# A hybrid attention and recurrent block on eight cores: the recurrent heads with their scans, PSUM banks and orders rewritten

## The chip, the cores and the metric

The kernel runs on the 8 cores of one Trainium2 chip. Each core computes one of 8 batch elements by itself; the cores share no data. The metric is the device time of the slowest core in microseconds (us). TensorE is PE in the rows, VectorE DVE, ScalarE ACT, GpSimd POOL and SyncE SP.

## What is computed

Two layers act on a stream of 2048 tokens by 1024 features with a context of 256 tokens ahead of it. The even layer has four heads of differential attention and four recurrent heads (HGRN2), run forwards and backwards; the odd layer is a gated MLP and a short convolution. The change is in the recurrent heads:

```python
def hgrn_gates(f_raw, lb):
    f = lb + (1.0 - lb) * jax.nn.sigmoid(f_raw.astype(jnp.float32))
    return 1.0 - f, jnp.log(f)

    def step(S, inp):            # chunks of 64 tokens
        qb, kb, vb, gb = inp
        G = jnp.cumsum(gb, axis=2)
        diff = G[:, :, :, None, :] - G[:, :, None, :, :]
        decay = jnp.exp(jnp.where(mask, diff, -jnp.inf))
        A = jnp.einsum('bhtk,bhsk,bhtsk->bhts', qb, kb, decay)
        o = jnp.einsum('bhts,bhsv->bhtv', A, vb) + jnp.einsum('bhtk,bhkv->bhtv', qb * jnp.exp(G), S)
        G_last = G[:, :, -1:, :]
        S_new = jnp.exp(G_last[:, :, 0, :])[..., None] * S + jnp.einsum('bhsk,bhsv->bhkv', kb * jnp.exp(G_last - G), vb)
```

The output of a head goes through an RMS norm, is multiplied by its SiLU gate, and joins the attention output for one projection.

## The kernel before

Everything is written by hand for five engines, each with its own in-order program and semaphores between them. The stages are: projections, attention (to about 478 us in the trace), recurrent heads (`*_hgrn`, to 836 us), the joint where the next stage's weights arrive, the MLP part (`*_tail`) and the convolution (`*_conv`).

The recurrent stage works in 20 **pairs**, five for each head. Pair p of a head holds forward block p and backward block (5 - p) % 5. Block 0 is the context (256 tokens), blocks 1 to 4 have 512 tokens. So the pair p = 0 is short. A software pipeline runs over **steps** s = 0, 1, ...; in step s the decay gates of pair s are computed, the exponentials of pair s - 1, and the state updates of a pair one behind. The table `HGRN_STEP` fixes the order of the kinds of work in a step on each engine. The kinds, with the lines of the profile:

- f: two projections (L777 q, L769 f) into PSUM banks 0 and 1. ScalarE then makes the sigmoid from Exp (L892), Ln (L896) and Exp (L900), and the log decay with Ln (L907).
- scan: VectorE sums the log decay inside chunks of 64 tokens, forwards L1051 and backwards L1053. Mask, data and result all lie in SBUF.
- mid: seven small VectorE operations (L981 to L992) form what rebases a sum from the chunk's end to its middle. GpSimd subtracts the middle (L1094).
- E: ScalarE takes two exponentials for each direction (L924 with the sign plus, L925 minus) and the small factors m (L918).
- kg (GpSimd L1102) and qg (VectorE L1033) are keys and queries times those exponentials. T is the transpose of kg (PE L786, copied by ScalarE L881). A is the score of a block (PE L796) and its triangular mask (VectorE L1001).
- U: the state updates. PE L816 makes the products, VectorE adds them up one chunk after the other (L1020), GpSimd scales four states at a time (Smid, L1120).
- O, SS, fin: the output of a block (PE L829, L835), its square (ScalarE L941), the sum of squares (PE L855), Ln and Exp of it (ScalarE L947, L949), and the products (VectorE L1058, GpSimd L1108).
- v and gate: the value projection (L749, copied by ScalarE L868) and the SiLU gates (L758, L872).
- ada: 16 pieces of the later modulation vectors, a 512 KB load each (L129), two small products (PE L843) and an addition on VectorE (L1038). wo: the output weights times a gate, on VectorE (L1062).

A PSUM bank has a count of how often it was filled and read. A writer waits for `free` (all earlier readers) and a reader for `full`. `stage_end` makes all engines wait for one another between attention and the first f.

## Time and profile before

| What | us |
|---|---|
| Median of three runs (lowest to highest) | 1193.18 (1192.44 to 1195.61) |
| Profiled execution, slowest core | 1192.8 |
| All eight cores in it | 1186.7 to 1192.8 |
| Attention's last score is evaluated | 478.2 |
| Scans of step 0, 5 and 19 end | 520.6, 594.0, 794.3 |
| First product of the MLP stage | 835.9 |

The profile is of one execution on the slowest core. Times in the rows count from its first instruction. The granted clock is TensorE's, as a share of 2.4 GHz. In groups, the idle time ahead of an operation is put down to what released it last.

### The profile page before, as it was taken

Reading aid. Unit: us, or ns where it says so; the run is one execution under the profiler, and the core shown is the slowest. Engines: PE = TensorE matmul, PEld = TensorE weight load, DVE = VectorE, ACT = ScalarE, POOL = GpSimd, SP = SyncE. Lnnn points to the kernel's source line nnn. Section 1 sums busy time; section 2 is a strip of 40 time slices with the busy share of each in tenths; the row PEclk is TensorE's granted clock in tenths of the full one; section 3 lists DMA queues with packets and bytes.
Section 4 is the critical chain, followed back from the end, with each engine's and each line's share of the span. In section 5 each row is a group of like instructions: output and inputs, shape, how many; then the busy total and the mean of one; then the engine's idle time right before and its main releaser. Section 6 shows DMA issues by size and latency. Waiting matters only on the chain.

```text
span 1192.8 us, 21809 instructions; the slowest of 8 cores (1186.7 to 1192.8 us)
## 1 busy us (share of the span) xinstructions
PE 1004.8 (84%) x7453; PEld 529.0 (44%) x7453; DVE 688.1 (58%) x1500; ACT 684.5 (57%) x985; POOL 504.4 (42%) x475
## 2 busy tenths in 40 slices
PE   1589999999999999998785765734799997899998
PEld 0244554555565556444343343422344443344443
DVE  3359896244334433225979989896476664255343
ACT  1056666999999999368777585852234443222200
POOL 2279995111111111124857766685345453123100
PEclk9899999999999999998798796966799998899999
DMA  9971210400000000244241411157933324420168
GB/s 206 156 161 54 72 36 1 72 2 1 2 16 2 2 2 2 54 54 54 37 63 19 63 19 19 20 109 169 236 102 106 110 90 106 71 71 19 71 212 281
DMA packets 44797, 87.64 MB, mean 73 GB/s; under 512 B 4848, under 2 KB 29584, under 8 KB 43536
## 3 DMA queue, kind: packets, MB, share of 16 engines
q0 software_dynamic: 26544, 29.36, 17.0%
q1 hardware_dynamic: 18144, 56.89, 15.3%
q8 instruction: 60, 0.98, 0.3%
q14 instruction: 49, 0.40, 0.1%
HBM read 98.81 MB, written 16.79 MB: 97 GB/s over the span
## 4 chain that ended last, share of the span: by engine, by line
PE 63%; DVE 14%; issue 9%; DMA 5%; ACT 5%; POOL 3%; DVEq 1%; another core or an unknown queue 0%; ACTq 0%; POOLq 0%; SPq 0%
PE psum L477 13%; PE psum L1414 9%; PE psum L441 8%; PE psum L1249 6%; PE psum L1423 5%; DMA arena<-ada_w 3%; PE psum L777 3%; PE psum L749 2%; PE psum L285 2%; PE psum L288 2%; PE psum L758 2%; DVE arena L1020 2%; DMA arena<-x 2%; PE psum L299 2%; PE psum L293 2%
## 5 line engine op out<-in xcount | busy, mean ns | idle before, releaser
L492 ACT ACTIVATE arena<-psum 128x1024 bf16<-128x1024 f32 x288 | 266.2, 1108 | 7.9 <-PE psum L477 7.9
L477 PE MATMUL psum<-arena 128*128 128x129 bf16 x2304 | 184.1, 222 | 8.2 <-DVE arena L510 6.0
L477 PEld LDWEIGHTS psum<-arena 128*128 128x128 bf16 x2304 | 131.7, 98 | 77.0 <-issue 62.0
L441 PE MATMUL psum<-arena 64*128 64x512 bf16 x576 | 112.5, 388 | 2.0 <-DVE arena L364 1.2
L1414 PE MATMUL psum<-arena 128*128 128x512 bf16 x512 | 112.9, 384 | 0.0
L548 POOL TENSOR_TENSOR arena<-arena 128x4 f32<-128x4 f32 x16 | 16.1, 1008 | 218.4 <-DVE arena L532 218.4
L1120 POOL TENSOR_TENSOR arena<-arena 128x512 bf16<-128x512 f32 x64 | 87.4, 1385 | 29.4 <-DVE arena L1020 29.4
L1249 PE MATMUL psum<-arena 128*128 128x512 bf16 x384 | 87.9, 386 | 0.0
L1414 PEld LDWEIGHTS psum<-arena 128*128 128x128 bf16 x512 | 50.6, 99 | 61.8 <-issue 2.8
L1020 DVE SCALAR_TENSOR_TENSOR arena<-arena,psum 128x128 f32<-128x128 f32 x272 | 73.3, 339 | 7.9 <-PE psum L816 4.5
L816 PE MATMUL psum<-arena 64*128 64x128 bf16 x288 | 18.0, 256 | 69.2 <-DVE arena L1020 59.0
L769 PE MATMUL psum<-arena 128*128 128x512 bf16 (+1 forms) x320 | 72.6, 386 | 1.4 <-ACTq L109 1.4
L1222 PE MATMUL psum<-arena 128*128 128x512 bf16 x256 | 61.4, 396 | 4.8 <-POOL arena L1108 4.8
L1509 POOL TENSOR_TENSOR arena<-arena 128x512 bf16<-128x512 f32 x16 | 26.1, 1629 | 92.8 <-DVE arena L1481 92.8
L390 POOL TENSOR_TENSOR arena<-arena 128x1024 bf16<-128x1024 f32 x18 | 42.4, 2356 | 39.3 <-DVE arena L340 39.1
L1102 POOL TENSOR_TENSOR arena<-arena 128x512 bf16<-128x512 f32 (+1 forms) x40 | 48.2, 1218 | 25.4 <-ACT arena L925 16.9
L510 DVE COPY arena<-psum 128x390 f32<-128x390 f32 (+1 forms) x48 | 21.9, 512 | 63.2 <-PE psum L477 63.2
L538 DVE COPY arena<-psum 128x512 bf16<-128x512 bf16 x16 | 6.8, 425 | 89.1 <-PE psum L452 89.1
L1249 PEld LDWEIGHTS psum<-arena 128*128 128x128 bf16 x384 | 37.6, 99 | 43.3 <-issue 3.1
L1283 ACT ACTIVATE arena<-arena 128x1024 bf16<-128x1024 f32 x16 | 16.9, 1058 | 68.0 <-DVE arena L1321 68.0
L1423 PE MATMUL psum<-arena 128*128 128x512 bf16 x256 | 55.4, 379 | 0.0
L402 POOL TENSOR_TENSOR arena<-arena 128x16 f32<-128x16 f32 (+1 forms) x18 | 50.0, 2775 | 12.6 <-DVE arena L357 12.6
(189 smaller groups left out, 1987.7 us busy)
## 6 DMA issues: line engine op xcount, KB each, us to landing
arena<-x SPq DMA_DIRECT2D x32, 512.0 KB, 4.6
out<-arena SPq DMA_DIRECT2D x32, 512.0 KB, 5.2
arena<-ada_w POOLq DMA_DIRECT2D x16, 512.0 KB, 5.8
arena<-out SPq DMA_DIRECT2D x16, 512.0 KB, 5.7
arena<-ada_w POOLq DMA_DIRECT2D x4, 1024.0 KB, 31.7
arena<-even_w_A POOLq DMA_DIRECT2D x4, 1024.0 KB, 57.6
arena<-even_w_out SPq DMA_DIRECT2D x8, 512.0 KB, 6.5
arena<-odd_w_D POOLq DMA_DIRECT2D x4, 1024.0 KB, 13.2
```

Source lines behind the costliest of these rows:

```text
L402: pool.tensor_tensor(out=k.qrs[t % 2][:, lo:16], in0=k.qss[t % 2][:, lo:16], in1=k.mh[:, lo:16], op=ALU.pow).then_inc(s["qrs"], 1)
L441: mm = pe.matmul(k.bank(3 + 2 * (g % 2) + m), lhsT=k.qkT[rows, 4 + b // 4, j * 128:(j + 1) * 128], rhs=k.qkT[rows, b // 4, q0:q0 + 512], s ...
L477: mm = pe.matmul(acc_of(k, m, t)[:, 0:129], lhsT=k.Et[g % 3][:, m * 512 + t * 128:m * 512 + (t + 1) * 128], rhs=k.vaug[:, j, b // 4, 0:129 ...
L492: e = act.activation(out=k.Et[g % 3], in_=k.psum[:, 3 + 2 * (g % 2):5 + 2 * (g % 2), :].rearrange("p b n -> p (b n)"), func=AF.Exp)
L769: mm = pe.matmul(k.bank(u.bank)[:, 0:nt], lhsT=k.wB[h % 2][:, 1 + d, c, :], rhs=k.hT[:, c, t0:t0 + nt], start=(c == 0), stop=(c == 7))
L1020: dve.scalar_tensor_tensor(out=k.Vin[d][:, cn % 8, :], in0=k.Vin[d][:, c % 8, :], scalar=k.m[d][:, c:c + 1], in1=pu, op0=ALU.mult, op1=ALU ...
L1102: pool.tensor_tensor(out=k.kg[d][:, 0:nt], in0=k.sig[par][d][:, 0:nt], in1=k.lf[par][d][:, 1:1 + nt], op=ALU.mult).then_inc(s["kg"], 1)
L1120: pool.tensor_tensor(out=k.Smid[d][:, c0 - 4:c0, :], in0=k.Vin[d][:, c0 % 8:c0 % 8 + 4, :], in1=k.m[d][:, c0:c0 + 4].unsqueeze(2).to_broad ...
L1222: mm = pe.matmul(k.bank(u.bank), lhsT=k.yT[:, c, t * 128:(t + 1) * 128], rhs=k.o_wo[c][:, n * 512:(n + 1) * 512], start=(c == 0), stop=(c ...
L1249: mm = pe.matmul(k.bank(u.bank), lhsT=k.h1[:, c, i * 128:(i + 1) * 128], rhs=k.wC[:, g, c, :], start=(c == 0), stop=(c == 7))
L1414: mm = pe.matmul(k.bank(u.bank), lhsT=k.wD[j][:, g, c, :], rhs=k.h1[:, c, b * 512:(b + 1) * 512], start=(c == 0), stop=(c == 7))
L1423: mm = pe.matmul(k.bank(u.bank), lhsT=k.yT[:, c, i * 128:(i + 1) * 128], rhs=k.o_wo[c][:, n * 512:(n + 1) * 512], start=(c == 0), stop=(c ...
```

## The change

It rewrites the recurrent stage and keeps its mathematics.

1. **Scans.** The mask now restarts a sum behind the middle of each chunk (`smask[:, 32::64] = 0`), not at its start, and sums run across chunk borders. A value at a chunk's middle is then the decay from middle to middle, so the seven operations of mid are gone. One operation of ScalarE (`M`, L959) takes their exponentials for both directions, and a second (L963, "joint") that of the border between two pairs. GpSimd subtracts the middle from 32 or 33 of the 64 columns only.
2. **PSUM homes.** ScalarE writes the log decay into PSUM banks 0 and 1, where the scans read it, and the plus exponential into banks 2 and 3, where qg reads it. A has banks 2 and 3 after that.
3. **One bank for the rest.** T, q, ada, mods and SS take the one of banks 6 and 7 that does not hold the step's output O. The modulation pieces (ada) are copied by ScalarE instead of VectorE, in steps 4 to 17 in place of 1 to 17.
4. **One output a step** in steps 6 to 9 of each head's cycle (`outputs_of`), where before two came in one step and two in the next. SS closes the PE's step, its Ln and Exp (`SS_prev`) come in the next step.
5. **Orders.** In each step VectorE does the masks A of the pair before ahead of its first state updates. All 16 gates stand ahead of the loop, all 18 v inside steps 0 to 3, copied by VectorE. `stage_end` is gone; the tiles are laid out anew so that loads and constants come earlier.
6. **Joint.** The tiles of x, `bc1` and the MLP constants are loaded ahead of the last five pieces of the output weights, and ahead of the last output.

```diff
 HGRN_STEP = {
-    "pe": (("v", 0), ("gate", 0), ("f", 0), ("T", 0), ("ada", 0), ("U0", 0), ("q", 0), ("A", 0), ("mods", 0), ("O", 0), ("U1", 0), ("SS", 0)),
...
+    "pe": ("O_early", "U0", "f", "U1", "v", "O_late", "q0", "T", "A", "q1", "ada", "mods", "SS"),
+    "act": ("M", "SS_prev", "E0", "f0", "E1", "f1", "ln", "lf", "O", "q0", "T", "q1", "ada", "mods"),
+    "dve": ("mods", "A_prev", "U0", "qg", "fin_prev", "U1", "v", "scan", "wo"),
+    "pool": ("load", "sub", "kg", "U0", "fin_prev", "U1", "ada"),
 }
...
+    def free_bank(self):
+        return 6 if self.n_out == 0 else 6 + (self.n_out - 1) % 2
...
         elif what == "T":
-            self.of["T", a] = bk.take(2)
+            self.of["T", a] = bk.take(self.free_bank())
...
+        elif what in ("q", "ada", "mods"):
+            self.of[what, a, i] = bk.take(self.free_bank())
         elif what == "O":
-            self.of["O", a, i] = bk.take((6, 7)[self.n_out % 2])
+            self.of["O", a, i] = bk.take(7 - self.n_out % 2)
...
         elif what == "SS":
-            self.of["SS", a, i] = bk.take((2, 3)[self.of["n", a, i] % 2])
+            self.of["SS", a, i] = bk.take(self.free_bank() if a < 3 else self.of["n", a, i] % 2)
...
+def act_decays(k, of, a, d):
...
+    act.activation(out=k.Em[d][:, 0:nt], in_=H, func=AF.Exp, scale=-sa, bias=k.lbv[:, 3, d, h:h + 1]).then_inc(s["Em"], 1)
+    if p:
...
+        act.activation(out=k.bank(u.bank), in_=H, func=AF.Exp, scale=sa).then_inc(s["Ep"], 1)
...
+            act.activation(out=k.mt[a % 4][:, 0:16].rearrange("p (d c) -> p d c", d=2)[:, :, 0:nch].unsqueeze(3), in_=mids, func=AF.Exp).then_inc(s["mid"], 1)
...
-                dve.tensor_tensor(out=k.qg[h % 2][d][:, (b - 1) * 512:b * 512], in0=k.qf[:, (b - 1) * 512:b * 512], in1=k.G[d], op=ALU.mult).then_inc(s["qg"], 1)
+                dve.tensor_tensor(out=k.qg[h % 2][d][:, (b - 1) * 512:b * 512], in0=k.qf[:, (b - 1) * 512:b * 512], in1=k.bank(2 + d), op=ALU.mult).then_inc(s["qg"], 1)
...
+                dve.tensor_tensor_scan(out=k.Hb[par][:, d, 1:1 + nt], data0=k.smask[:, 0:nt], data1=k.bank(d)[:, 0:nt], initial=first, op0=ALU.mult, op1=ALU.add).then_inc(s["G"], 1)
```

What stands on the engines shows it best. VectorE, a full step in the middle of the stage, before (L981 to L992 is mid):

```order
L981 TENSOR_TENSOR arena<-arena 128x8
L982 COPY arena<-arena 128x8
L985 TENSOR_TENSOR arena<-arena 128x8
L988 TENSOR_TENSOR arena<-arena 128x8
L989 TENSOR_TENSOR arena<-arena 128x8
L992 TENSOR_TENSOR arena<-arena 128x8
L1038 TENSOR_TENSOR arena<-psum,arena 128x2
L1020 SCALAR_TENSOR_TENSOR arena<-arena,psum 128x128 x8
L1001 TENSOR_TENSOR arena<-psum,arena 128x512 x2
L1033 TENSOR_TENSOR arena<-arena 128x512 x2
L1051 SCALAR_TENSOR_TENSOR arena<-arena 128x512
L1053 SCALAR_TENSOR_TENSOR arena<-arena 128x512
```

and now (L1021 is the mask of A, L1041 the state update, L1054 qg, L1081 the output's product, L1076 the scans):

```order
L1021 TENSOR_TENSOR arena<-psum,arena 128x512 x2
L1041 SCALAR_TENSOR_TENSOR arena<-arena,psum 128x128 x8
L1054 TENSOR_TENSOR arena<-arena,psum 128x512 x2
L1081 SCALAR_TENSOR_TENSOR arena<-psum,arena 128x512
L1041 SCALAR_TENSOR_TENSOR arena<-arena,psum 128x128 x8
L1076 SCALAR_TENSOR_TENSOR arena<-arena,psum 128x512 x2
```

The small operations and the piece of ada are gone, and qg and the scans now name PSUM as a source.

ScalarE, a full step without q, now (L959 and L963 are M and joint, L995 and L997 SS_prev, L901 and L905 the two exponentials, L890, L938, L942 and L949 the gate, L989 the square, L927 the copy of T, L980 that of ada):

```order
L959 ACTIVATE arena<-arena 128x16
L963 ACTIVATE arena<-arena 128x1
L995 ACTIVATE arena<-psum,arena 128x512
L997 ACTIVATE arena<-arena 128x512
L901 ACTIVATE arena<-arena 128x512
L905 ACTIVATE psum<-arena 128x512
L890 ACTIVATE arena<-psum 128x512
L901 ACTIVATE arena<-arena 128x512
L905 ACTIVATE psum<-arena 128x512
L890 ACTIVATE arena<-psum 128x512
L938 ACTIVATE arena<-arena 128x512 x2
L942 ACTIVATE arena<-arena 128x512 x2
L949 ACTIVATE psum<-arena 128x512 x2
L989 ACTIVATE arena<-psum 128x512
L927 COPY arena<-psum 128x1024
L980 COPY arena<-psum 128x2
```

The copies of T and of ada stand at the end of the step, behind the whole gate; before, the copy of T opened it.

PE, the same step, now (L855 and L861 are O, L842 is U, L794 f, L811 T, L822 A, L869 ada, L882 SS):

```order
L855 MATMUL psum<-arena 128x128 x8
L861 MATMUL psum<-arena 128x64 x16
L842 MATMUL psum<-arena 128x128 x8
L794 MATMUL psum<-arena 128x512 x16
L842 MATMUL psum<-arena 128x128 x8
L811 MATMUL psum<-arena 128x128 x8
L822 MATMUL psum<-arena 128x128 x8
L869 MATMUL psum<-arena 128x1 x16
L882 MATMUL psum<-arena 128x512
```

SS is the last of the step, behind ada, and the next step opens with O in steps 3 and 4 of a head's cycle; in the other steps O stands behind U.

## Rows read from the trace of the kernel before

**Rows 1.** Stretches: us; busy us (count) of PE, PEld, DVE, ACT, POOL; clock; DMA; GB/s:

```profile
660.00:740.00 80.00, 53.84 (x435) 29.37 (x436) 73.17 (x146) 50.13 (x94) 54.39 (x50) 0.81 0.27 37
...
808.00:836.00 28.00, 12.64 (x120) 7.87 (x119) 16.80 (x27) 7.57 (x12) 14.32 (x10) 0.68 0.74 172
```

**Rows 2.** VectorE in time: scans of steps 5 and 19, updates; start, us:

```profile
592.52 1.46 DVE L1053 TENSOR_TENSOR_SCAN arena<-arena 128x256 f32<-128x256 f32 x1
593.90 2.12 DVE L1020 SCALAR_TENSOR_TENSOR arena<-arena,psum 128x128 f32<-128x128 f32 x8
...
792.27 1.99 DVE L1053 TENSOR_TENSOR_SCAN arena<-arena 128x512 f32<-128x512 f32 x1
```

**Rows 3.** Groups of VectorE from 520 to 836 us; busy us, mean ns, idle before:

```profile
L1033 DVE TENSOR_TENSOR arena<-arena 128x512 bf16<-128x512 f32 x32 | 46.2, 1471 | 5.2 <-ACT arena L924 5.2
...
L1001 DVE TENSOR_TENSOR arena<-psum,arena 128x512 bf16<-128x512 f32 x32 | 20.5, 682 | 4.6 <-PE psum L796 4.6
...
L985 DVE TENSOR_TENSOR arena<-arena 128x8 f32<-128x8 f32 (+1 forms) x20 | 18.3, 913 | 0.0
```

**Rows 4.** Single lines: duration in ns, min/median/max:

```profile
L1053 DVE TENSOR_TENSOR_SCAN arena<-arena x20: 666/1725/1995, 519.9 to 792.3; 128x512 f32<-128x512 f32 x16, 128x256 f32<-128x256 f32 x4
```

```profile
L985 DVE TENSOR_TENSOR arena<-arena x20: 156/1017/1136, 520.9 to 796.7; 128x8 f32<-128x8 f32 x16, 128x4 f32<-128x4 f32 x4
```

```profile
L1120 POOL TENSOR_TENSOR arena<-arena x64: 1032/1054/4418, 563.5 to 817.4; 128x512 bf16<-128x512 f32 x64
```

**Rows 5.** All engines in time, 736 to 768 us; start, us, [idle before, releaser]:

```profile
740.44 1.01 ACT L881 COPY arena<-psum 128x1024 bf16<-128x1024 bf16 x1 [5.21 <-PE psum L786]
...
741.35 1.10 ACT L892 ACTIVATE arena<-psum 128x512 f32<-128x512 f32 x2
...
741.81 0.40 PE L816 MATMUL psum<-arena 64*128 64x128 bf16 x8 [0.80 <-ACT arena L881]
...
742.15 3.63 PE L777 MATMUL psum<-arena 128*128 128x512 bf16 x16
...
743.54 1.16 ACT L900 ACTIVATE arena<-arena 128x512 f32<-128x512 f32 x2
...
750.59 0.54 PE L843 MATMUL psum<-arena 128*128 128x1 bf16 x16 [0.26 <-DMA arena<-ada_w]
...
753.13 5.00 PE L777 MATMUL psum<-arena 128*128 128x512 bf16 x16
...
756.36 0.63 ACT L924 ACTIVATE arena<-arena 128x512 f32<-128x512 f32 x1 [0.74 <-POOL arena L1094]
...
757.51 0.62 ACT L924 ACTIVATE arena<-arena 128x512 f32<-128x512 f32 x1
...
757.96 0.61 PE L829 MATMUL psum<-arena 128*128 128x128 bf16 x8
...
758.41 0.63 PE L835 MATMUL psum<-arena 128*128 128x64 bf16 x16
...
759.93 2.01 PE L855 MATMUL psum<-arena 128*128 128x512 f32 x4
...
761.54 1.54 ACT L907 ACTIVATE arena<-arena 128x512 f32<-128x512 f32 x2
...
762.97 0.70 ACT L947 ACTIVATE arena<-psum,arena 128x512 f32<-128x512 f32 x1
```

**Rows 6.** One stretch of one microsecond, columns as in rows 1:

```profile
754.00:755.00 1.00, 1.00 (x4) 0.41 (x3) 0.79 (x5) 0.37 (x1) 0.41 (x1) 0.50 0.00 0
```

**Rows 7.** The chain that ended last, in time, at the joint; start, us:

```profile
835.89 6.27 PE psum L1222 x16
843.02 13.85 DMA arena<-x
```

**Rows 8.** DMA issues: KB each, median us to landing:

```profile
arena<-even_w_out SPq DMA_DIRECT2D x8, 512.0 KB, 6.5
...
arena<-odd_w_C POOLq DMA_DIRECT2D x1, 3072.0 KB, 23.4
```

567 lines of the change are left out of this document (288 added, 279 removed).

## The prediction, written before the change ran

> **What bounds the kernel now.** I read the table of stages first, since the averages of the whole span say nothing about the recurrent stage. Between 660 and 740 us VectorE is busy for 73.17 of 80 us, while PE has 53.84, ScalarE 50.13 and GpSimd 54.39, at a mean granted clock of 0.81 [rows 1]. VectorE bounds the loop. Its pace comes from the ends of its scans: step 5 ends at 592.52 + 1.46 = 594.0, step 19 at 792.27 + 1.99 = 794.3 [rows 2]. That is 200.3 us for 14 steps, 14.3 us a step. The groups then show what VectorE spends [rows 3]: qg takes 1471 ns, while the mask of A, of the same size but with one source in PSUM, takes 682. An operation on 8 columns (L985) takes 913 ns in the mean. The single lines say why [rows 4]: the same operation takes 156 ns at best and 1017 in the median, a scan 666 to 1995, and GpSimd's scaling of states 1032 to 4418. VectorE's operations with two sources in SBUF and GpSimd's stretch one another.
>
> The Trainium skill (SBUF — State Buffer, Who interferes with whom) says that a VectorE instruction with two SBUF inputs contends with a GpSimd instruction that reads SBUF, and one with a single SBUF input does not. The trace agrees, by 1471 against 682 ns.
>
> **What the change takes off VectorE.** Mid is seven operations a step; its largest group alone is 18.3 us, idle not counted [rows 3]. Qg with its source in PSUM should take what the mask takes, so 32 x (1.47 - 0.68) = 25 us less. The scans get a PSUM source too. No row has a scan from PSUM; it is bounded by the best scan of 256 columns, 0.67 us and so some 1.25 for 512, and by today's worst, 1.99 [rows 4]. I take 1.25, as the masks and updates with one SBUF source are steady. VectorE's full step is then masks 1.3, updates 2 x 2.12 (eight at once [rows 2]), qg 1.3, fin 0.7, scans 2.5: 10.1 us. GpSimd gains as well: its scaling falls to about 1.03 us each. VectorE stops being the bound. The question is what is late next.
>
> **What is late next: a chain through one PSUM bank.** I follow a full step of the new order at the durations of rows 5. T, q, ada and SS all use the bank that does not hold the step's output, so PE may write each only when ScalarE has read the one ahead. ScalarE reads T and ada at the end of its step, behind the whole gate. SS closes PE's step, and the next O needs the bank that SS held. From ScalarE's copy of ada on, step 3 or 4 of a head goes:
> - 0.3 to PE (L881 ends at 741.45, PE goes on at 741.81), SS 1.0 (2.01 for two outputs): 1.3
> - to ScalarE 0.15, Ln 0.7: 0.85
> - to PE 0.2, O 0.9 (757.96 to 759.04, less the overlap of two outputs): 1.1
> - U 0.4, first half of f 1.75 (3.63 for both): 2.15
> - to ScalarE 0.2, Exp 0.55: 0.75
> - the second exponentials 1.15 (756.36 to 757.51), Exp 0.55: 1.7
> - Ln, Ln, Exp, Exp 2.4 (to 744.70, six such operations from 741.35 on take 3.35)
> - log decay 1.5, square 0.6 (like L924), copy of T 1.0: 3.1
> - to PE 0.3, ada 0.54, to ScalarE 0.15, its copy 0.2: 1.2
> The sum is 14.5 us [rows 5]. M, the Exp of SS_prev and the first pair of exponentials (2.2 us) hide behind SS, O, U and f. VectorE's scans end 1 us before M could start, GpSimd's work 1 to 2 us, so neither is late.
>
> The other steps by the same rows: step 2 has no O ahead of f (-1.1) but a q, whose copy (0.6) stands between the square and T, so that T's transposes (0.5, eight products like O's first, and two hand-overs of 0.2) no longer hide: 14.1 to 14.3. Step 0 has a short gate (-1.7 and -0.5 on ScalarE) and two q in the chain q, T, q, ada; the second q adds 1.75 on PE, two hand-overs and a copy: 14.7. Step 1 has neither SS_prev nor the plus exponentials and comes to 11.9. Steps 6 to 19 are three times 1 to 4 (54.9 us) and twice 0 (29.4): 194.1; two steps hold a second ada, 1 us each. Step 5 leaves 5 us between its last scan and the next M (q, T, q, ada). The distance that was 200.3 is 194.1 + 5 = 199 to 201: no gain, though VectorE lost a quarter of its work.
>
> **The clock.** PE works 52% of such a step, against 67% now. Its work ends with A, and only ada comes in the 4 us before SS. In the rows, the granted clock falls to 0.50 after such gaps [rows 6], and the same 16 products of f take 5.00 instead of 3.63 us [rows 5]. What comes first after the gap is now on the chain: SS (+0.9) and, half the time, O and U (+1.1). Nothing bounds this better than those two values, 0 and 2.3 us a step. I take 1.2, as in the rows the clock comes back in the middle of a stretch of PE's work: 14 x 1.2 = 17 us. So the distance is 217 us, +16.
>
> **The head of the stage.** 16 gates, then 5 v inside step 0, replace 13 v and 4 gates: 28 us of products from 478 on, at full clock. `stage_end` and seven reloads of ScalarE's tables go. But 18 v follow in steps 0 to 3, in steps 2 and 3 through bank 7 alone, each waiting for VectorE's copy (1.75 + 0.65 + two hand-overs, 2.8 us each). Step by step I get PE at 506 at the first f, then scans at 519, 536, 554, 574, 585 and 593, against 594.0 now [rows 2]. With 2 us for the clock in steps 3 to 5: +1.
>
> **Drain and joint.** From the last scan to the first product of the MLP stage it is 835.9 - 794.3 = 41.6 us now [rows 2, 7]. The new chain without waiting for loads: masks and updates of the last pairs to 20 us, two outputs, and the last two outputs behind them through two banks, 33 us; at the 0.68 clock of that stretch [rows 1] some 37. But the order of loads works against it. The 3 MB of odd_w_C takes 23.4 us, each piece of even_w_out 6.5 [rows 8], and five pieces now stand behind 2.6 MB of x, `bc1` and constants. By these rates the pieces 3 to 5 land at 34 us, and VectorE has their products (wo) ahead of the last outputs' fin. That gives 47. I take 43 (+1.4). In return the first tiles no longer wait for x: the 13.85 us wait of [rows 7] shrinks to what other work hides, -6.7 (22.3 us to the steady state of the MLP stage now, 15.6 by its own operations).
>
> **Sum.** +1 + 16 + 1.4 - 6.7 = +11.7 us on the profiled 1192.8, which is 1204.5. The median of the runs is 0.4 above the profiled span: **1205 us**.
>
> **Rivals.**
> 1. *The clock holds.* The chain binds, but PE keeps its full clock, as U, f and O lie closer together than I count. Then the 17 us, the 2 of the head and some 3 of the drain go: 1183. For it: PE's 0.40 us for U after 0.80 us idle, at full clock [rows 5]. Against it: the mean of 0.81 today with more work [rows 1]. It decides above a mean clock of 0.93 between 600 and 800 us.
> 2. *The chain is hidden, and the busiest engine sets the pace.* If hand-overs are shorter or ScalarE writes faster to PSUM, the bound is ScalarE's own work, 11.4 us in a full step with q and 50.8 in five steps. With the idle share of VectorE now (80 / 73.17) it is 11.1 us a step. 14 x (14.3 - 11.1) = 45 us less in the loop, the drain at 47: -45 + 5 - 7 - 1 = -48, or 1145. For it: all engines have 20% and more idle in my chain. Against it: the order is in the program, and every link is an in-order engine.
> 3. *The clock stays low.* The drain shows that it can stay near half for long (0.68 in the mean) [rows 1]. With all 2.3 us and one more on q and f, 14 x 1.5 = 21 more: 1226.
>
> The Trainium skill (Perfetto Trace Analysis, Identifying the Most-Contended Engine) says to optimize the engine with the highest occupancy first. By that rule the change comes out like rival 2, at 1145; VectorE's 73.17 of 80 us agrees with it about today, and says nothing of the chain.
>
> That the scans stay at 1.5 to 2.0 us is possible as the mask is still in SBUF; it costs nothing up to the 1 us of slack, then 0.5 us a step, inside the range.
>
> **Chances.** A measurement of this kernel can tell a change from none at about 0.3%, or 3.6 us. Forecast 0.45, with its own range of 1192 to 1216; rival 1 0.22; rival 2 0.18; rival 3 0.15. Faster: rival 2 and most of rival 1, 0.35. Same: the lower edge of the forecast and the upper of rival 1, 0.12. Slower: the rest, 0.53. The range must take in half of rivals 2 and 3 each: 1150 to 1228.
>
> **What the profile will show.** Right, if VectorE's idle share in the loop is over 25%, qg and scans have narrow spreads (0.65 and 1.25 us), ScalarE waits each step for T, ada, SS and the first f with PE as releaser, and PE's U, O and SS wait for ScalarE. The step is then 14.5 to 16 us. Wrong, if a full step is under 13 us, or if VectorE is still over 85% busy. The drain is right if VectorE waits for even_w_out ahead of a fin.

## The result and the profile after

The changed kernel takes 1221.51 us in the median (1220.17 to 1224.73, four runs), beside 1193.18 for the kernel before in the same comparison: a ratio of 1.024, interval 1.022 to 1.026. It is slower by about 28 us. All ratios and medians here and below leave out the runs in which the cores of one half of the chip showed a lower granted clock than the others and took longer. The kernel before gave 1191.9 to 1196.0 us in the different comparisons, so the ratios are the better number.

By stretches, as the mean over the eight cores of the profiled execution (worked out from each core's scans and first product of the MLP; lowest and highest core in brackets; "forecast" and the last numbers are differences to before):

| Stretch | before | forecast | after |
|---|---|---|---|
| To the end of the scans of step 5 | 594.3 (590.9 to 596.6) | +1 | 595.2 (592.8 to 599.6), +0.9 |
| From there to the scans of step 19 (14 steps) | 199.5 (197.5 to 200.3) | +16 | 217.0 (212.7 to 221.6), +17.5 |
| Last scan to first product of the MLP | 41.6 (40.8 to 42.1) | +1.4 | 49.0 (46.2 to 51.4), +7.4 |
| From there to the end | 354.6 (353.5 to 356.9) | -6.7 | 352.4 (351.5 to 353.9), -2.2 |

That is +23.8 us in the mean span. The time is that of the slowest core, which lies 2.9 us above the mean before and 5.4 above it after, since the cores now differ more in the loop: +26.3 between the two spans. The rows below are of that slowest core.

The table of stages after, to be read beside [rows 1]:

```profile
core 7: us, PE busy (x) PEld busy (x) DVE busy (x) ACT busy (x) POOL busy (x), PEclk, DMA share, GB/s
660.00:740.00 80.00, 55.63 (x465) 28.98 (x462) 43.89 (x107) 50.46 (x97) 45.49 (x49) 0.79 0.38 50
808.00:836.00 28.00, 13.97 (x109) 7.55 (x107) 22.66 (x47) 13.40 (x23) 18.97 (x17) 0.62 0.66 135
```

VectorE fell from 73.17 to 43.89 us of 80, the fullest engine is busy for 55.63 of 80, and still a step takes longer. The groups of the recurrent stage after, to be read beside [rows 3, 4]:

```profile
L1136 POOL TENSOR_TENSOR arena<-arena 128x512 bf16<-128x512 f32 x64 | 67.0, 1072 | 4.9 <-DVE arena L1041 4.9
L1076 DVE TENSOR_TENSOR_SCAN arena<-arena,psum 128x512 f32<-128x512 f32 x32 | 39.2, 1267 | 14.0 <-ACT psum L949 14.0
L1054 DVE TENSOR_TENSOR arena<-arena,psum 128x512 bf16<-128x512 f32 x32 | 21.9, 684 | 22.5 <-ACT psum L905 22.3
L1021 DVE TENSOR_TENSOR arena<-psum,arena 128x512 bf16<-128x512 f32 x32 | 20.9, 679 | 31.4 <-PE psum L861 30.8 <-PE psum L822 0.5
L890 ACT ACTIVATE arena<-psum 128x512 f32<-128x512 f32 x32 | 19.0, 594 | 32.2 <-PE psum L794 31.8
L927 ACT COPY arena<-psum 128x1024 bf16<-128x1024 bf16 x16 | 16.1, 1006 | 19.7 <-PE psum L811 19.7
L995 ACT ACTIVATE arena<-psum,arena 128x512 f32<-128x512 f32 x16 | 11.0, 685 | 18.6 <-PE psum L882 18.6
L976 ACT COPY arena<-psum 128x512 f32<-128x512 f32 x16 | 9.3, 580 | 31.9 <-PE psum L802 31.9
L869 PE MATMUL psum<-arena 128*128 128x1 bf16 x256 | 8.9, 164 | 24.8 <-ACT arena L927 21.6 <-ACT arena L976 2.5 <-ACT arena L980 0.8
```

The sizes came out as forecast: qg 684 ns, scans 1267, GpSimd's scaling 1072. But now ScalarE waits for PE and PE for ScalarE: for f 31.8 us, for T 19.7, for SS 18.6 and for q 31.9 on one side, ahead of ada 21.6 on the other. Step 18 on PE shows the links in order of time (L802 q, L811 T, L822 A, L869 ada, L882 SS, L855 and L861 the output, L842 updates, L794 f):

```profile
783.83 0.61 PE L811 MATMUL psum<-arena 128*128 128x128 bf16 x8 [1.90 <-ACT arena L976]
785.79 0.57 PE L869 MATMUL psum<-arena 128*128 128x1 bf16 x16 [0.91 <-ACT arena L927]
786.76 2.04 PE L882 MATMUL psum<-arena 128*128 128x512 f32 x2 [0.40 <-ACT arena L980]
789.73 1.01 PE L855 MATMUL psum<-arena 128*128 128x128 bf16 x8 [0.93 <-ACT arena L995]
790.54 1.06 PE L861 MATMUL psum<-arena 128*128 128x64 bf16 x16
791.53 0.61 PE L842 MATMUL psum<-arena 64*128 64x128 bf16 x8
792.07 5.51 PE L794 MATMUL psum<-arena 128*128 128x512 bf16 x16
```

Each of the first four waits for ScalarE to read the bank ahead, and from SS on the products run at half clock: SS 2.04 us, and f 5.51 where [rows 5] has 3.63 (the first nine of its 16 products are slow). By step, counted from scan end to scan end, a head takes 14.9, 14.5, 18.0, 16.8 and 12.3 us for steps 1, 2, 3, 4 and 0 in the mean of the cores. The granted clock moves with it inside a step. Two windows in steps 2 and 3 of the third head:

```profile
core 7: us, PE busy (x) PEld busy (x) DVE busy (x) ACT busy (x) POOL busy (x), PEclk, DMA share, GB/s
700.00:708.00 8.00, 4.32 (x63) 2.83 (x60) 4.49 (x5) 6.24 (x11) 2.05 (x2) 0.95 0.00 1
708.00:716.00 8.00, 6.79 (x40) 3.45 (x41) 2.61 (x9) 3.08 (x7) 3.42 (x4) 0.50 0.52 68
```

The drain, VectorE after the last scan (L1085 the output weights times their gate, L1081 fin):

```profile
840.03 1.64 DVE L1041 SCALAR_TENSOR_TENSOR arena<-arena,psum 128x128 f32<-128x128 f32 x6 [1.03 <-PE psum L842]
853.57 3.73 DVE L1085 TENSOR_TENSOR arena<-arena 128x1024 bf16<-128x1024 f32 x3 [11.90 <-DMA arena<-even_w_out]
857.21 1.41 DVE L1081 SCALAR_TENSOR_TENSOR arena<-psum,arena 128x512 f32<-128x512 f32 x2
```

and the chain that ended last has that load as its longest piece of the stretch:

```profile
831.85 21.63 DMA arena<-even_w_out
```

At the joint of the kernel before, [rows 7] show such a piece too: 13.85 us are the time of a load of x. The wait for it on VectorE was shorter:

```profile
857.03 1.29 DVE L1321 TENSOR_TENSOR arena<-psum,arena 128x512 f32<-128x512 f32 x2 [2.76 <-DMA arena<-x]
```

### The profile page after: what moved, and what is told of

Same layout as the page of the kernel before. It is cut to its first block, busy times and chain, and to the rows that moved or that the text cites. A ratio compares the mean times of both kernels' runs of the same rounds, so it can differ in the third digit from the quotient of the medians.

```text
span 1219.1 us, 21680 instructions; the slowest of 8 cores (1207.5 to 1219.1 us)
## 1 busy us (share of the span) xinstructions
PE 1023.7 (84%) x7453; PEld 531.0 (44%) x7453; DVE 624.8 (51%) x1379; ACT 665.0 (55%) x967; POOL 466.3 (38%) x475
## 3 DMA queue, kind: packets, MB, share of 16 engines
q1 hardware_dynamic: 18144, 56.89, 14.4%
## 4 chain that ended last, share of the span: by engine, by line
PE 67%; ACT 9%; issue 8%; DVE 7%; DMA 6%; POOL 3%; another core or an unknown queue 0%; ACTq 0%; DVEq 0%; POOLq 0%; SPq 0%
PE psum L464 13%; PE psum L1428 9%; PE psum L428 7%; PE psum L1263 6%; PE psum L1437 5%; PE psum L794 4%; DMA arena<-ada_w 3%; PE psum L772 3%; PE psum L782 2%; PE psum L272 2%; PE psum L275 2%; PE psum L882 2%; PE psum L286 2%; PE psum L280 2%; DMA arena<-even_w_out 2%
## 5 line engine op out<-in xcount | busy, mean ns | idle before, releaser
L464 PEld LDWEIGHTS psum<-arena 128*128 128x128 bf16 x2304 | 130.8, 98 | 76.6 <-issue 61.6
L552 POOL TENSOR_TENSOR arena<-arena 128x4 f32<-128x4 f32 x16 | 16.1, 1008 | 216.9 <-DVE arena L521 216.9
L1041 DVE SCALAR_TENSOR_TENSOR arena<-arena,psum 128x128 f32<-128x128 f32 x272 | 73.7, 341 | 30.0 <-PE psum L842 19.3
L1263 PE MATMUL psum<-arena 128*128 128x512 bf16 x384 | 88.0, 387 | 0.0
L794 PE MATMUL psum<-arena 128*128 128x512 bf16 (+1 forms) x320 | 82.2, 422 | 0.0
L1428 PEld LDWEIGHTS psum<-arena 128*128 128x128 bf16 x512 | 50.7, 99 | 61.8 <-issue 2.9
L1136 POOL TENSOR_TENSOR arena<-arena 128x512 bf16<-128x512 f32 x64 | 67.0, 1072 | 4.9 <-DVE arena L1041 4.9
L1523 POOL TENSOR_TENSOR arena<-arena 128x512 bf16<-128x512 f32 x16 | 26.1, 1628 | 92.8 <-DVE arena L1495 92.8
L1263 PEld LDWEIGHTS psum<-arena 128*128 128x128 bf16 x384 | 37.6, 100 | 43.4 <-issue 3.3
L1110 POOL TENSOR_TENSOR arena<-arena 128x256 f32<-128x256 f32 (+3 forms) x40 | 22.5, 586 | 82.8 <-ACT arena L959 82.4
L794 PEld LDWEIGHTS psum<-arena 128*128 128x128 bf16 x320 | 34.4, 112 | 42.3 <-issue 20.8
## 6 DMA issues: line engine op xcount, KB each, us to landing
arena<-odd_w_D POOLq DMA_DIRECT2D x4, 1024.0 KB, 10.5
```

The lines of the kernel that those rows point to most:

```text
L464: mm = pe.matmul(acc_of(k, m, t)[:, 0:129], lhsT=k.Et[g % 3][:, m * 512 + t * 128:m * 512 + (t + 1) * 128], rhs=k.vaug[:, j, b // 4, 0:129 ...
L794: mm = pe.matmul(k.bank(u.bank)[:, 0:nt], lhsT=k.wB[h % 2][:, 1 + d, c, :], rhs=k.hT[:, c, t0:t0 + nt], start=(c == 0), stop=(c == 7))
L1041: dve.scalar_tensor_tensor(out=k.Vin[d][:, cn % 8, :], in0=k.Vin[d][:, c % 8, :], scalar=m_of(k, a, d, c), in1=pu, op0=ALU.mult, op1=ALU.a ...
L1136: pool.tensor_tensor(out=k.Smid[d][:, c0 - 4:c0, :], in0=k.Vin[d][:, c0 % 8:c0 % 8 + 4, :], in1=m_of(k, a, d, c0, 4).unsqueeze(2).to_broad ...
L1263: mm = pe.matmul(k.bank(u.bank), lhsT=k.h1[:, c, i * 128:(i + 1) * 128], rhs=k.wC[:, g, c, :], start=(c == 0), stop=(c == 7))
L1428: mm = pe.matmul(k.bank(u.bank), lhsT=k.wD[j][:, g, c, :], rhs=k.h1[:, c, b * 512:(b + 1) * 512], start=(c == 0), stop=(c == 7))
```

## The experiments

The theory: PE and ScalarE hand each other one PSUM bank several times a step, and the gaps cost PE its clock. The rival: an engine's own work, or VectorE where it still waits, sets the pace. Each run is read by the same four stretches as above, as means over the eight cores of one profiled execution. The last column is the sum of the two before it:

| Run | ratio | scan 5 | 14 steps | to MLP | rest | both |
|---|---|---|---|---|---|---|
| before | 1 | 594.3 | 199.5 | 41.6 | 354.6 | 396.2 |
| after | 1.024 | 595.2 | 217.0 | 49.0 | 352.4 | 401.4 |
| e1 masks behind | 1.037 | 599.5 | 229.6 | 49.7 | 353.2 | 402.9 |
| e2 ada ahead | 1.021 | 597.4 | 212.4 | 48.2 | 354.8 | 403.0 |
| e3 added products | 1.016 | 597.8 | 204.9 | 49.2 | 352.9 | 402.1 |
| e4 qg twice | 1.026 | 598.6 | 215.9 | 49.5 | 351.4 | 400.9 |
| e5 own banks | 0.998 | 595.5 | 184.4 | 49.2 | 355.2 | 404.4 |
| e6 loads back | 1.020 | 596.8 | 218.8 | 40.7 | 353.0 | 393.7 |
| e7 products late | 1.026 | 597.4 | 216.1 | 34.8 | 365.5 | 400.3 |
| e8 e5 and e3 | 1.007 | 597.8 | 193.9 | 50.1 | 354.9 | 405.0 |
| e9 odd_w_C late | 1.025 | 598.8 | 217.4 | 45.9 | 354.5 | 400.4 |
| e10 SS's bank alone | 1.018 | 601.4 | 206.0 | 51.1 | 353.5 | 404.6 |
| e11 e5 and orders | 0.996 | 602.3 | 178.8 | 49.4 | 355.9 | 405.3 |
| e12 e11 and e9 | 0.997 | 600.5 | 181.4 | 38.3 | 358.1 | 396.4 |
| e13 v behind | 1.031 | 603.1 | 215.7 | 49.4 | 352.3 | 401.7 |
| e14 pieces ahead | 1.023 | 596.8 | 216.9 | 36.2 | 359.5 | 395.7 |
| e15 all | 0.986 | 596.1 | 176.9 | 35.3 | 358.9 | 394.2 |
| e16 e15, v between | 0.990 | 599.5 | 179.2 | 34.1 | 363.0 | 397.1 |

The intervals of the ratios are 0.002 to either side (0.003 for e4, e7, e9, e13 and e14, 0.007 for e3). e5's ratio is my division of 1190.2 (two runs) by 1192.2. Up to the scans of step 5, runs in which nothing ahead of them was edited (after, e6, e7, e9, e10, e14) lie between 595.2 and 601.4, so a difference of 6 us there says nothing. Part of it is there before the loop: e9 to e12, in whose comparison the kernel before took 1196.0, end the scans of step 0 at 519.7 to 522.7, the changed kernel at 517.6.

**e1: the masks alone.** 
```diff
-    "dve": ("mods", "A_prev", "U0", "qg", "fin_prev", "U1", "v", "scan", "wo"),
+    "dve": ("mods", "U0", "A_prev", "qg", "fin_prev", "U1", "v", "scan", "wo"),
```


> Undoes one part alone: VectorE's masks of A stand behind the first four state updates (U0) of a step, not ahead of them. In the profile of the changed kernel the two masks are idle 31.4 us in all, 30.8 of it for outputs' products on PE, and the first updates queue behind them. Theory of the chain (ScalarE and PE hand one PSUM bank to each other; VectorE is not on the path): the 31 us are slack, PE's second U product can come sooner, the masks reach banks 2 and 3 about 2 us later, which the second exponential hides; the time stays within 4 us of 1221.5. Rival (VectorE's masks hold the loop up where they wait 3.8 us for PE's output): 4 steps of each of three heads give back up to 2 us each, some 15 to 25 us less, 1197 to 1207.

Measured 1237.8 us, 16 more, of it 12.6 in the 14 steps. Both expectations miss, and the sign of this part of the change is the other way: masks ahead are worth 16 us. ScalarE's second exponentials write the banks that the masks read:

```profile
L905 ACT ACTIVATE psum<-arena 128x512 f32<-128x512 f32 x32 | 19.0, 593 | 36.0 <-DVE arena L1021 36.0
```

That wait, 36.0 us in all, is 0.0 in the changed kernel. VectorE's 31.4 us at the masks was slack, as the theory says, but the masks are a link of the chain as soon as they come later.

**e2: ada ahead of q and T.** 
```diff
-    "pe": ("O_early", "U0", "f", "U1", "v", "O_late", "q0", "T", "A", "q1", "ada", "mods", "SS"),
+    "pe": ("O_early", "U0", "f", "U1", "v", "O_late", "ada", "q0", "T", "A", "q1", "mods", "SS"),
-    "act": ("M", "SS_prev", "E0", "f0", "E1", "f1", "ln", "lf", "O", "q0", "T", "q1", "ada", "mods"),
+    "act": ("M", "SS_prev", "E0", "f0", "E1", "f1", "ln", "ada", "lf", "O", "q0", "T", "q1", "mods"),
```


> Takes the ada link out of the chain: PE computes a step's ada products behind the late output and ahead of q, T and A, and ScalarE copies them behind Ln and Exp of the gate instead of at the end of its step. Nothing is left out. Chain theory: PE writes SS right behind ScalarE's copy of T; the hand-over to PE, the products and the copy (0.3 + 0.54 + 0.8 + 0.16, some 1.5 us in the profile) leave each of the 14 steps that hold an ada, and the gap in PE's work is shorter: 15 to 28 us less, 1193 to 1206. Rival (the engines' own work or the clock alone sets the pace, the link is hidden behind VectorE's scans, which end about 1 us before M): under 5 us less, 1216 or more. In between, 8 to 14 us less, the scans are late next.

1219.9 us, 2 less with overlapping intervals, and 4.6 in the 14 steps. In steps 0 and 2 the move gives 1.8 and 1.5 us, some of the link's size; in steps 1 it costs 1.3 (16.2 for 14.9), and q's products now wait for ada's copy in the same bank:

```profile
L976 ACT COPY arena<-psum 128x512 f32<-128x512 f32 x16 | 9.4, 587 | 42.2 <-PE psum L802 42.2
L802 PE MATMUL psum<-arena 128*128 128x512 bf16 x128 | 38.3, 453 | 13.1 <-ACT arena L980 9.4 <-ACT arena L927 2.7 <-ACT arena L976 0.9
```

The expectation treated the link as removed when it was only moved. That made e5 the test.

**e3: products that keep PE busy.** 
```diff
+FILL = 8
...
+        elif what == "fill":
+            for d in range(2):
+                w.wait_ge(s["S%d" % d], 35 * h + min(35, 4 * (pair_groups(p)[-1] + 1)))
+            for c in range(FILL):
+                pe.matmul(k.bank(4), lhsT=k.hT[:, c % 8, 0:128], rhs=k.hT[:, c % 8, 0:512], start=True, stop=True, skip_group_check=True)
```


> Measures the clock's share: eight products of 128x512 that nobody reads are added on PE behind T and A in 17 steps, into bank 4 when VectorE has read it. They add 1.75 us of work a step at full clock in the gap ahead of ada and SS, which PE now spends idle. Nothing is left out of the computation. Clock theory: the granted clock of the loop rises from 0.79 to over 0.9, f's 16 products of steps 3 and 4 take 3.6 to 4.3 us in place of 5.3, SS 1.0 in place of 2.0, O and U likewise; this gives 2 to 3 us in such a step, less up to 1 us where the added products delay ada: 8 to 20 us less in all, 1202 to 1213. Rival (the clock does not follow the work, or what it slows is not on the path): the added products only delay ada and SS, 0 to 15 us more.

The products stand behind A in PE's order, in steps 2 to 18. Faster by 11 us (1210.7, three runs from 1209.8 to 1219.6, ratio 1.016) with more work. The granted clock goes from 0.79 to 0.94, and the rows of step 18 change with it:

```profile
660.00:740.00 80.00, 60.91 (x554) 32.23 (x551) 47.80 (x112) 54.38 (x106) 50.72 (x55) 0.94 0.39 54
```
```profile
779.47 1.10 PE L892 MATMUL psum<-arena 128*128 128x512 f32 x2 [0.40 <-ACT arena L990]
781.50 0.61 PE L860 MATMUL psum<-arena 128*128 128x128 bf16 x8 [0.93 <-ACT arena L1005]
782.83 3.63 PE L799 MATMUL psum<-arena 128*128 128x512 bf16 x16
```

The waits for ScalarE are the same, SS, output and f are at full clock. In the mean, steps 3 and 4 take 16.0 and 14.4 us for 18.0 and 16.8: the clock cost at least 2.0 and 2.4 us in each, as the added products may cost something themselves. Steps 1, 2 and 0 are the same within 0.3. The 14 steps are 12.1 us shorter. What the page TensorE: Matmul & The Clock Gate of the Trainium skill says (A second HAM failure mode: psum-queue depth-cycling), that products cycling through PSUM banks pause often enough to lose and regain the clock between bursts, agrees with these 0.79 and 0.94.

**e4: qg twice.** Each multiplication is followed by itself, waiting for the first.


> Measures VectorE's slack: each of the 32 multiplications that form qg is made twice, one after the other, so a full step has 1.4 us more on VectorE, half of it behind the second exponential. The result is the same. Chain theory: VectorE waits 0.5 us ahead of a step's scans and its scans end 1 to 2 us before M; the second doubling uses this up, so 0 to 6 us more. Rival (VectorE still bounds the loop): 32 x 0.7 = 22 us more.

1226.3 us, 4.8 more than 1221.5, with overlapping intervals; 22 would be VectorE's bound. The 14 steps are not longer. VectorE does not bound the loop.

**e5: own banks for SS and ada.** 
```diff
-            self.of["SS", a, i] = bk.take(self.free_bank() if a < 3 else self.of["n", a, i] % 2)
+            self.of["SS", a, i] = bk.take(4 if a < 3 else self.of["n", a, i] % 2)
...
-        elif what in ("q", "ada", "mods"):
+        elif what == "q":
             self.of[what, a, i] = bk.take(self.free_bank())
+        elif what in ("ada", "mods"):
+            self.of[what, a, i] = bk.take(5)
```
PE also waits ahead of each for VectorE's updates of that step, which read these banks.


> Takes SS and ada out of the one bank that they share with q and T: SS goes to bank 4, ada and the transposed modulations to bank 5, as soon as VectorE has read the state updates there. Orders stay. SS then waits for the square only, not for the copies of T and ada, and the next output only for the copy of T. Chain theory (refined by e2: whatever shares that bank is paid for, wherever it stands): the copy of T, the products and copy of ada and SS leave the path, some 3 us in steps 3 and 4 of a head and 1 to 2 in the others, and PE's gap is shorter, so the clock comes back in part: 25 to 45 us less than 1221.5, so 1177 to 1197. Rival (ScalarE waits for VectorE's scans instead, which end 1 us before M): under 12 us less. If the clock alone were the cause, under 10 us less.

1190.2 us, 31 less, within what the chain theory gave, and as fast as the kernel before. The 14 steps go from 217.0 to 184.4; steps 3 and 4 take 13.0 and 12.5 us for 18.0 and 16.8. No engine's work changed. The granted clock between 660 and 740 us is higher too, 0.87 to 0.91 on the eight cores for 0.78 to 0.82, so the 32.6 us are the shorter chain and the clock that it gives back.

```profile
758.75 1.10 PE L894 MATMUL psum<-arena 128*128 128x512 f32 x2
759.70 0.61 PE L863 MATMUL psum<-arena 128*128 128x128 bf16 x8
760.14 0.63 PE L869 MATMUL psum<-arena 128*128 128x64 bf16 x16
```
```profile
L1007 ACT ACTIVATE arena<-psum,arena 128x512 f32<-128x512 f32 x16 | 10.9, 681 | 5.3 <-PE psum L894 5.0
```

SS follows ada's products and the output follows SS with no wait, and ScalarE waits 5.3 us for SS in place of 18.6.

**e10: SS's bank alone.**


> Half of e5: only SS has a bank of its own (4), ada stays in the shared bank, and orders stay. PE's SS still stands behind ada in its program, and so behind the copy of T. The next output need not wait for Ln of SS any more, only for ada's copy. Chain theory: of the 38 us that e5 took from the loop, this gives the part of SS alone: 1.0 + 0.15 + 0.7 us less the hand-over in the six steps 3 and 4 of the loop, some 1.5 each, and the shorter gap between SS and output at PE: 8 to 20 us less than 1221.5. Rival (the whole gain of e5 came from SS, ada was hidden): 28 us or more less.

The 14 steps take 206.0: 11.0 us less, of e5's 32.6. The other 21.6 came when ada left the bank too. The total is 1217.4, which is 7 us less by the ratios (1.018 for 1.024); the scans of step 5 come 6 us later here, and why is open, as nothing of the edit works ahead of step 6.

**e8: e5 with the added products.**


> The banks of e5 and the eight added products of e3 together. If the clock is lost in gaps that the chain makes, e5 has shortened the gaps already, and the fill gives less than it gave alone (15 us in the loop): 0 to 8 us less than e5, or up to 10 us more where the added work is now on PE's path. If the gap is as long as before: 10 to 15 us less than e5.

Slower than e5 by 11 us by the ratios, and by 9.5 in the 14 steps. The gap that they filled is gone, and they are work on the path now. So e3's gain was the cost of that gap and no free remedy. e3 and e8 also compare the banks at nearly the same clock, 0.93 to 0.95 and 0.92 to 0.94 between 600 and 800 us: with the products in both, own banks take 11.0 us off the 14 steps (193.9 for 204.9). So the chain itself is worth some 11 us or more of e5's 32.6; how the rest divides between chain and clock stays open.

**e6, e7, e14: the drain.** e6 loads pieces 3 to 7 of even_w_out ahead of x; e7 moves VectorE's products with them behind the last fin; e14 does part of both:
```diff
-            if s == N_PAIRS + c // 3:
+            if s == N_PAIRS + (0, 0, 0, 2, 2, 2, 3, 3)[c]:
```


> Undoes the order of loads at the joint: the last five pieces of even_w_out are loaded ahead of the tiles of x, bc1 and the MLP constants, as in the kernel before. Nothing else changes. Theory of the drain (VectorE's products with pieces 3 to 5 stand ahead of the last outputs' fin and wait 11.9 us for their load): the wait goes and the last outputs come 8 to 10 us sooner, but the first tiles of the MLP wait for x again, at most by the 13.85 us of the kernel before: 4 us less to 4 us more in all. Rival (the loads are bound by bytes only, the order does not matter): the wait of VectorE stays over 8 us, and the time is the same.

> VectorE's five products with pieces 3 to 7 of even_w_out stand behind the last outputs' fin, not between. Loads keep their order. Theory of the drain: VectorE waits for no load ahead of a fin; the last two outputs, which PE starts at 858 after 12.75 us of waiting for VectorE, start at about 846, and the first product of the MLP comes at 858 to 862, if pieces 3 to 7 do not hold it then: 3 to 9 us less than 1221.5. Rival (the pieces themselves are late, so that PE waits for them a moment later): within 2 us of 1221.5.

> Drain alone, both orders at once: pieces 3 to 5 of even_w_out are loaded ahead of x, bc1 and the constants, 6 and 7 behind them; VectorE's products with 3 to 5 stand behind the fin of the first pair of last outputs, those with 6 and 7 behind the last fin. Theory of the queueing (each order alone only moved the wait): VectorE waits under 3 us for a piece, the first product of the MLP comes 36 to 40 us after the last scan in place of 46.3, and the time is 4 to 9 us less than 1221.5. Rival (bytes bound it: some 11 MB at 160 to 190 GB/s between 818 and 885): the first product is sooner, but what follows waits for bc1, the constants or pieces 6 and 7, and the time is within 3 us of e6's 1218.

e6 is the clear one: 7.7 us less from the last scan to the end (393.7 for 401.4), 4 us less in the time (1217.4). On all eight cores the piece for which VectorE waits ahead of the fin lands 0.5 to 2.1 us behind odd_w_C, the 3 MB load that GpSimd issues. The wait is 5.83 us on the slowest core (2.99 to 6.80 on the others) in place of 11.90, and the first tiles do not wait for x:

```profile
847.19 3.69 DVE L1085 TENSOR_TENSOR arena<-arena 128x1024 bf16<-128x1024 f32 x3 [5.83 <-DMA arena<-even_w_out]
850.80 1.40 DVE L1081 SCALAR_TENSOR_TENSOR arena<-psum,arena 128x512 f32<-128x512 f32 x2
```

So the order of loads, the part of the change that the forecast credited with 6.7 us, costs more than it brings. e7 gains 1 us in these stretches and nothing in the time (1224.6): its first product of the MLP comes 14 us sooner behind the last scan, and PE then stops for VectorE's products with late pieces:

```profile
855.45 1.44 PE L1236 MATMUL psum<-arena 128*128 128x512 bf16 x3 [4.03 <-POOL arena L1124]
867.12 0.61 PE L1236 MATMUL psum<-arena 128*128 128x512 bf16 x1 [6.91 <-DVE arena L1085]
868.38 6.81 PE L1236 MATMUL psum<-arena 128*128 128x512 bf16 x25 [0.65 <-DVE arena L1085]
```

e14 gains 5.7 us in these stretches and 2 in the time (1 by the ratios), less than e6 alone: on the slowest core VectorE hardly waits ahead of a fin, but 7.73 and 4.93 us for pieces 6 and 7.

**e9: odd_w_C two steps later.** In the changed kernel GpSimd issues the 3 MB of odd_w_C ahead of pieces 3 to 7 of even_w_out.


> The changed kernel, only with the 3 MB load of odd_w_C issued by GpSimd two steps later in its program, behind the state updates of the last pair, so that pieces 3 to 5 of even_w_out, x, bc1 and the constants have the DMA engines for themselves. Theory of the drain (what VectorE waits 11.9 us for is late because 16 engines are busy with odd_w_C and the loads ahead of the pieces): the wait shrinks to under 5 us, and the first product of the MLP comes 6 to 10 us sooner, 1211 to 1216 in all, if odd_w_C is still there in time. Rival (odd_w_C, then landing some 20 us later, holds up the first gate of the MLP, which uses it at 884): the wait goes, and the time is within 3 us of 1221.5 or above.

Nothing in the time (1.025), but the cores part in two. Pieces 3 to 5 are there in time now on all of them, or at most 2.7 us late. On cores 1, 5 and 7 VectorE waits for no piece at all, and the first product of the MLP comes 34.8 to 35.8 us behind the last scan; on the other five it waits 17.0 to 20.1 us for pieces 6 and 7, and the first product comes after 50.6 to 53.0. First core 3, the slowest, then core 7:

```profile
840.60 0.62 POOL L1167 DMA_DIRECT2D arena<-odd_w_C  x1
865.48 2.44 DVE L1085 TENSOR_TENSOR arena<-arena 128x1024 bf16<-128x1024 f32 x2 [20.04 <-DMA arena<-even_w_out]
```
```profile
844.52 0.62 POOL L1167 DMA_DIRECT2D arena<-odd_w_C  x1
845.32 4.34 DVE L1085 TENSOR_TENSOR arena<-arena 128x1024 bf16<-128x1024 f32 x2
```

On core 3 odd_w_C takes 24.6 us and lands at 865.2. Pieces 6 and 7 are issued behind it, at 841.8 and 843.0, and land at 865.4 and 866.6. On core 7 they are issued ahead of it, at 840.5 and 841.6, and land at 845.2 and 846.8. The same holds on all eight cores: of pieces 6 and 7, one issued behind odd_w_C lands 0.2 to 1.4 us after it, one issued ahead 4.2 to 5.5 us after its own issue. So odd_w_C is a cause of the wait, as the theory of the drain says, but two steps later it still meets the last two pieces on five cores. Where it does not, some of the gain goes to a later wait of 6.5 to 7.4 us for x, and the two last stretches take 391.4 to 394.8 us for 401.4 in the changed kernel. What the kernel would take with odd_w_C behind all eight pieces on every core, no run shows.

**e11, e12: orders on top of e5.** In e11, PE's f is cut in two and ScalarE copies q earlier; e12 adds e9.
```diff
...
+    "pe": ("O_early", "f0", "U0", "f1", "U1", "v", "O_late", "q0", "T", "A", "q1", "ada", "mods", "SS"),
+    "act": ("M", "SS_prev", "E0", "f0", "E1", "f1", "ln", "q0", "lf", "O", "T", "q1", "ada", "mods"),
```


> The banks of e5, and two moves: PE computes the first half of f ahead of the first state updates, which wait for Ln of SS now; ScalarE copies q behind Ln and Exp of the gate, ahead of the log decays, so that T's transposes hide behind them. Chain theory (in e5 ScalarE waits 2.3 us a step for f and 0.8 to 2.4 for T behind q): 1 to 2 us less in each of 14 steps, 15 to 25 us less than e5's 1189: 1164 to 1175. Rival (VectorE is late next, since its first updates come 1.3 us later): within 5 us of e5.

> e11 and e9 together. If loop and drain are apart, the gains add: e11 less what e9 gives against the changed kernel, or up to 5 us more than that, since a faster loop leaves the loads less time. If e9 gives nothing, this equals e11.

Ratio 0.996 for 0.998: the 14 steps are 5.6 us shorter, a third of what was expected, and the head 6.8 longer. Of this 5.0 are there at the scans of step 0, and the head is only 0.9 and 3.5 longer than in e10 and e9, of the same comparison; so f cut in two does not help there, and that it harms is not shown. In the loop M now waits up to 1.3 us for VectorE's scans, which follow its updates without a pause. e12 gains 9 us after the last scan and no time. Here six cores wait for no piece (first product after 33.9 to 34.9 us), and two wait 17.34 and 18.50 us; the slowest core is one of the two.

**e13: v at the end of the step.** PE makes v behind ada, VectorE copies it behind the scans.


> Head of the stage alone: in steps 0 to 3 PE makes the products of v at the end of its step, behind T and A, and VectorE copies them behind its scans, not ahead. Theory of the head (in step 3 VectorE's scans, ready to start at 566, wait to 577 behind four copies of v, each through the same bank, and ScalarE stands 10.6 us): steps 2 and 3 become 5 to 8 us shorter in all, less 1 to 2 us that v products then stand ahead of the next step's updates; scans of step 5 at 592 to 595 in place of 599.6, the whole 1214 to 1218. Rival (PE's own work, 17 us in such a step, bounds the head): scans of step 5 within 1.5 us of 599.6, the whole within 2 us of 1221.5.

Slower by 8 us: scans of step 5 at 603.1, 2 to 8 later than where the head is as in the changed kernel. The scans of step 3 come sooner, at 572.6 for 575.2, but step 4 takes 20.7 us for 10.2. The theory of the head falls. In the changed kernel, step 3 on PE (L772 is v):

```profile
562.44 1.90 PE L772 MATMUL psum<-arena 128*128 128x512 bf16 x8
566.35 2.74 PE L772 MATMUL psum<-arena 128*128 128x512 bf16 x8 [2.01 <-DVE arena L1012]
570.03 3.57 PE L772 MATMUL psum<-arena 128*128 128x512 bf16 x8 [0.94 <-DVE arena L1012]
574.54 1.89 PE L772 MATMUL psum<-arena 128*128 128x512 bf16 x8 [0.94 <-DVE arena L1012]
```

One v follows another only when VectorE has copied the one ahead, 3.7 to 4.5 us apart. Moved to the end of the step, the same row of four stands ahead of step 4's work on both engines:

```profile
584.24 0.69 DVE L1012 CAST arena<-psum 128x512 bf16<-128x512 f32 x1 [3.82 <-PE psum L772]
587.07 0.69 DVE L1012 CAST arena<-psum 128x512 bf16<-128x512 f32 x1 [2.14 <-PE psum L772]
```

**e15, e16: together.** e15 is e11, e13 and e14; e16 leaves e13 out.


> All that is meant to help together: own banks of SS and ada, first half of f ahead of the updates, q copied ahead of the log decays (e11), v behind the scans (e13), both orders of the drain (e14). If the three stretches are apart, e11's ratio of 0.996 to the kernel before falls by the gains of e13 (5 us) and e14 (5 us) to 0.985 to 0.990. If the drain is bound by bytes, only e13's part is seen: 0.991 to 0.994.

> e15 without the move of v: own banks, first half of f ahead, q copied ahead, both orders of the drain; v stands ahead of the scans as in the changed kernel. If the head is bound by the products and copies of v through one bank wherever they stand, as e13 showed, this is 5 to 8 us faster than e15: a ratio of 0.979 to 0.983 to the kernel before. If the move helps only beside the own banks, it is 3 to 8 us slower: 0.989 to 0.993.

e15 takes 1175.2 us, ratio 0.986 (0.984 to 0.988): it is faster than both kernels. It has 176.9 us for the 14 steps and 394.2 after the last scan. On seven cores VectorE still waits 3.3 to 7.6 us for a piece after the first product of the MLP; on the slowest core the first products run through:

```profile
820.16 8.56 PE L1251 MATMUL psum<-arena 128*128 128x512 bf16 x31 [5.13 <-POOL arena L1136]
```

e16 is 4 us slower by the ratios, with the scans of step 5 at 599.5 for 596.1, so the move of v, which harms alone, does not harm here. The difference in the head is within what unedited heads differ by; which part of e15 changes its sign is open.

## Why the prediction was right and wrong

The forecast was 1205 us and a slower kernel; it is slower, by 28 us instead of 12. 1221.5 lies in the range (1150 to 1228). The direction and the chain were foreseen, but two terms of the sum failed, drain and ramp. The profiled spans differ by 26.3 us where 11.7 were forecast, and the stages say where the 14.6 us are: 10.5 behind the last scan (6.0 drain, 4.5 ramp), 2.5 in the spread of the cores, 1.5 in the loop. The medians add 2 us, as this profiled span lies 2.4 us below its median and not 0.4.

- **VectorE stops being the bound: right.** Busy for 43.89 of 80 us; qg 684 ns for 680 (676 to 689), scans 1267 for 1250, scaling 1072 for 1030. e4 adds 0.7 us of VectorE's work 32 times, and the loop takes no more time for it.
- **A chain through one bank is late next: right, and shown** by e5, which takes two members out of the bank and 32.6 us off 14 steps, and by e8 against e3, 11.0 us at nearly the same clock. (A mere reordering in the bank, e2, gives 4.6.)
- **Its length and the clock: right in the mean.** Forecast 199 to 201 and 17 for the clock, 217 together; measured 217.0, and 204.9 with the added products at 0.94 (e3). (217 less 200.3 is 16.7, not the +16 of the sum.) The forecast counts a step from ScalarE's M to the next M; counted so, steps 1, 2, 3, 4 and 0 take 11.5, 15.1, 16.4, 17.3 and 15.6 us, where it had 11.9, 14.2, 14.5, 14.5 and 14.7 without the clock. The clock's loss, taken as 1.2 us in every step, is not spread evenly: e3 gives back 2.0 and 2.4 in steps 3 and 4, near the upper bound of 2.3, and nothing clear in the others, though its own products blur this. That the mean came out is in part luck. f, which the bound had left out, is slow for nine of its 16 products in step 18 on the slowest core (5.51 for 3.63). In steps 8, 13 and 18 it takes 5.3 to 5.5 us on this core and on core 2, the two with the longest loops (221.6 and 221.3 us), and 3.5 to 4.1 on the six others.
- **Head: right.** +1, measured +0.9. The scans of steps 2 and 3 come at 553.9 and 575.2, forecast 554 and 574.
- **Drain: the first step that failed, by its size.** The mechanism, that VectorE "has their products (wo) ahead of the last outputs' fin", is the wait of 11.90 us (12.65 to 16.43 on the others). But "I take 43", between 37 and 47, is 6 us short of the mean of 49.0, which lies above the upper end. The landing was right: pieces forecast at 34 us are multiplied from 853.57 on, 32 us behind the last scan (34 in the mean of the cores). From there to 867.47 it is 13.9 us of products, fin, outputs, norm and GpSimd's product, with no slack, and 14.6 in the mean, where 47 leaves 13. The prediction's own sum said 47; the 43 between the ends had no row behind it. What makes the landing late is odd_w_C first (e6, e9, e12) and the loads put ahead of the pieces second: in the changed kernel piece 3 lands 7.0 to 10.6 us behind odd_w_C, in e6 0.5 to 2.1.
- **Ramp: the second step that failed.** -6.7 forecast, -2.2 measured. The forecast read the 13.85 us of [rows 7] as a wait. They are the load's own time; VectorE waited 2.76 us for it, and 2.4 to 4.3 on the other cores. It also took 22.3 us to the steady state, from one core: from the first product of the MLP to the first of L1249 (L1263 now) it was 20.8 in the mean and is 18.1, not 15.6. And it took the whole gain from the order of loads. e6 has the pieces ahead of x, and 353.0 for 352.4, with no wait for x. So x ahead of the pieces bought nothing clear, while without it the drain is 8.3 us shorter.
- **Rival 1, the clock holds (1183):** refuted by the mean clock of 0.79 to 0.81 between 600 and 800 us. **Rival 2, the busiest engine:** refuted at 12 to 18 us a step. The rule to optimize the engine with the highest occupancy first (the Trainium skill, Perfetto Trace Analysis, Identifying the Most-Contended Engine) names VectorE in the kernel before, at 73.17 of 80. The measurement decides: relieved to 43.89, it left a slower kernel, and afterwards, with the fullest engine at 55.63, e5 left each engine its work and gave 31 us. **Rival 3 (1226)** has nearly the time, for the wrong reason: the loop with its clock came out at the forecast's 217, and the excess lies behind it.
- **Not foreseen: what the masks' place is worth**, 16 us (e1). The prediction looked at what VectorE waits for, not at who waits for the masks.
